# Layout changes by transposing transfers in place of PE transposes, in a decoder layer on eight cores

### What does this kernel compute?

```python
def reference(x, p, positions, norm_g, w_in, ...):
    h = _rmsnorm(x, norm_g[i])
    proj = h @ w_in[i]
    qa, ka, va, za, qg, kg, vg, glr, zg, gate_a, gate_b = jnp.split(proj, split_idx, axis=-1)
    att = _dilated_attention(qa, ka, va, pos, qk_norm_q[i], qk_norm_k[i]).astype(x.dtype)
    y_a = (att * jax.nn.silu(za)) @ w_att_proj[i]
    lin = _gla(qg, kg, vg, glr, gla_gate_w2[i], gla_gate_b[i], gla_norm_g[i]).astype(x.dtype)
    y_b = (lin * jax.nn.silu(zg)) @ w_gla_proj[i]
    y = jax.nn.sigmoid(gate_a) * y_a + jax.nn.sigmoid(gate_b) * y_b
    x = x + y @ w_out[i]
    ple_gate = jax.nn.sigmoid(_rmsnorm(x, ple_norm_g[i]) @ w_ple_gate[i])
    x = x + (p[i] @ w_ple[i]) * ple_gate
    return x
```

### What was edited?

In attention, in the own part of the linear attention and in the last stage, transposes by PE and the copies behind them go, and transposing transfers of SP's queue take their place. Keys and queries of a block are read from `kqn` and land in `kqT`, where DVE scales the query half in place; the attention output goes from `uab` to `uaT`; own keys of the linear attention from `ktT` to `ktk4`. The linear attention's output is stored to DRAM untransposed, straight from `ubb`, and the load that brings it back transposes it. The last stage's normed tiles go from `xn5` to `xnT`. PE keeps the transposes of the normed tokens `x` and of the halo's keys.

```diff
-        self.kT = self.ring("kT", 5, [128, 4, 128], BF16)
-        self.qT = self.ring("qT", 4, [128, 4, 128], BF16)
+        self.kqT = self.ring("kqT", 5, [128, 8, 128], BF16)
+        self.kT = [x[:, 0:4] for x in self.kqT]
+        self.qT = [x[:, 4:8] for x in self.kqT]
...
+    for u in range(16, 32):
+        h = u % 4
+        sp.wait_ge(s["ktT"], u + 1)
+        if u >= 20:
+            sp.wait_ge(s["kd_in%d" % h], 16 * ((u - 16) // 4))
+        if u == 20:
+            sp.wait_ge(s["gt_ps"], 8)
+        if u >= 24:
+            sp.wait_ge(s["kv_ps"], 8 * ((u - 24) // 4) + 8)
+        sp.dma_start_transpose(out=m.ktk4[(u // 4) % 2][:, :, h, :], in_=m.ktT[unit_tile(u)]).then_inc(s["kd_in%d" % h], 16)
...
+    def key_columns(b):
+
+        sp.wait_ge(s["rot"], b.n + 1)
+        if b.n >= 5 and OWN_THROUGH[b.n - 4]:
+            sp.wait_ge(s["scores"], 2 * OWN_THROUGH[b.n - 4])
+        nw = 1 if b.halo else 2
+        sp.dma_start_transpose(out=m.kqT[b.n % 5][:, 0:4 * nw, :],
+                               in_=m.kqn[b.n % 3][:, 0:nw].rearrange("p w h e -> p (w h e)")).then_inc(
+            s["kq_in%d" % (b.n % 3)], 16)
+
+    def out_columns(e):
+        sp.wait_ge(s["uab"], 2 * e.J + 2)
+        sp.dma_start_transpose(out=m.uaT[:, :, e.J * 128:(e.J + 1) * 128],
+                               in_=m.uab[e.J % 2].rearrange("p h e -> p (h e)")).then_inc(s["ua_in%d" % (e.J % 2)], 16)
+
     for i, a, b, c, e in iterations():
+        if e is not None:
+            out_columns(e)
+        if 1 <= i <= NB:
+            key_columns(ALLB[i - 1])
...
-            sp.dma_start(out=m.ubT[:, a.J].rearrange("p c t -> p (c t)"),
-                         in_=m.scru[a.J * 128:(a.J + 1) * 128, :]).then_inc(s["u_in"], 16)
+            sp.dma_start_transpose(out=m.ubT[:, a.J], in_=m.scru[a.J * 128:(a.J + 1) * 128, :]).then_inc(s["u_in"], 16)
...
+    def normed_columns(J):
+
+        sp.wait_ge(s["xm"], J + 1)
+        sp.dma_start_transpose(out=m.xnT[J], in_=m.xn5[J % 2]).then_inc(s["xnT_in%d" % (J % 2)], 16)
...
+        if J >= 4:
+            normed_columns(J - 4)
+    for J in range(NT - 4, NT):
+        normed_columns(J)
...
-    def transposes(b):
-        pvw = m.bankb[3].rearrange("p (w c t) -> p w c t", w=2, t=128)
-        if b.n >= 1:
-            pe.wait_ge(s["kT"], b.n)
-        if b.m >= 1:
-            pe.wait_ge(s["qT"], b.m)
-        if b.d == 1 and b.J >= 3:
-            pe.wait_ge(s["ua"], b.J - 2)
-        pe.wait_ge(s["rot"], b.n + 1)
-        for w in range(1 if b.halo else 2):
-            flat = m.kqn[b.n % 3][:, w].rearrange("p h e -> p (h e)")
-            for c in range(4):
-                t = pe.transpose(out=pvw[:, w, c, :], in_=flat[:, c * 128:(c + 1) * 128], identity=m.ident)
-        t.then_inc(s["tr"], 1)
-
-    def out_transposes(e):
...
-            t = pe.transpose(out=pvt[:, k, :], in_=flat[:, k * 128:(k + 1) * 128], identity=m.ident)
-        t.then_inc(s["ua_tr"], 1)
...
-            pe.wait_ge(s["kT"], b.n + 1)
+            if b.prev_halo:
+                pe.wait_ge(s["kq_in%d" % ((b.n - 1) % 3)], 16 * ((b.n - 1) // 3 + 1))
...
-    def gla_last():
...
-            t = pe.transpose(out=uv[:, c, :], in_=m.ubb[1][:, c * 128:(c + 1) * 128], identity=m.ident)
-        t.then_inc(s["ub_ps"], 1)
...
     def k_transposes(u):
-        bank = (2, 5)[u % 2] if u < 16 else 2
-        tv = m.bankb[bank][:, 0:512].rearrange("p (i t) -> p i t", t=128)
+        tv = m.bankb[(2, 5)[u % 2]][:, 0:512].rearrange("p (i t) -> p i t", t=128)
         pe.wait_ge(s["ktT"], u + 1)
-        if u >= 17:
-            pe.wait_ge(s["ktk"], u)
-        elif u >= 2:
+        if u >= 2:
             pe.wait_ge(s["ktk"], u - 1)
-        if 16 <= u < 20:
-            pe.wait_ge(s["hT"], min(30 + 2 * (u - 16), 32))
         src = m.ktT[unit_tile(u)]
...
-        pe.wait_ge(s["ktk"], 16 + 4 * n + 4)
+        if i == 0:
+            for h in range(4):
+                pe.wait_ge(s["kd_in%d" % h], 16 * (n + 1))
...
-    def out_transposes(j):
-        pe.wait_ge(s["ubb"], 4 * j + 4)
...
-            t = pe.transpose(out=uv[:, c, :], in_=m.ubb[j % 2][:, c * 128:(c + 1) * 128], identity=m.ident)
-        t.then_inc(s["ub_ps"], 1)
 
...
-    def transposes(J):
-        pe.wait_ge(s["xm"], J + 1)
...
-            t = pe.transpose(out=tv[:, c, :], in_=m.xn5[J % 2][:, c * 128:(c + 1) * 128], identity=m.ident)
-        t.then_inc(s["f_tr"], 1)
...
     def gate(J):
-        pe.wait_ge(s["xnT"], J + 1)
+        pe.wait_ge(s["xnT_in%d" % (J % 2)], 16 * (J // 2 + 1))
...
     for J in range(NT):
         out_proj(J)
-        if J >= 2:
-            transposes(J - 2)
-    pe.wait_ge(s["x1"], 30)
+    pe.wait_ge(s["x1"], 28)
     ple(0)
-    transposes(14)
+    gate(0)
     pe.wait_ge(s["x1"], 32)
-    gate(0)
-    transposes(15)
-    pe.wait_ge(s["xnT"], 16)
     for J in range(1, NT):
         ple(J)
...
-                act.wait_ge(s["ub_ps"], j - 1)
+                act.wait_ge(s["u_st%d" % (j % 2)], 16 * (j // 2))
...
-    def transposed(J):
-        act.wait_ge(s["f_tr"], J + 1)
-        tv = m.bankb[4 + J % 2].rearrange("p (c t) -> p c t", t=128)
-        act.activation(out=m.xnT[J], in_=tv, func=AF.Copy).then_inc(s["xnT"], 1)
...
-            v.wait_ge(s["tr"], n - 2)
+            v.wait_ge(s["kq_in%d" % (n % 3)], 16 * (n // 3))
...
-        if b is not None:
-            pvw = m.bankb[3].rearrange("p (w c t) -> p w c t", w=2, t=128)
-            v.wait_ge(s["tr"], b.n + 1)
-            if b.n >= 5 and OWN_THROUGH[b.n - 4]:
-                v.wait_ge(s["scores"], 2 * OWN_THROUGH[b.n - 4])
-            v.tensor_copy(out=m.kT[b.n % 5], in_=pvw[:, 0]).then_inc(s["kT"], 1)
-            if not b.halo:
-                if b.m >= 4:
-                    v.wait_ge(s["scores"], 2 * (b.m - 3))
-                v.tensor_scalar(out=m.qT[b.m % 4], in0=pvw[:, 1], scalar1=m.gprod, scalar2=None, op0=ALU.mult).then_inc(
-                    s["qT"], 1)
+        if b is not None and not b.halo:
+            v.wait_ge(s["kq_in%d" % (b.n % 3)], 16 * (b.n // 3 + 1))
+            v.tensor_scalar(out=m.qT[b.n % 5], in0=m.qT[b.n % 5], scalar1=m.gprod, scalar2=None, op0=ALU.mult).then_inc(
+                s["qT"], 1)
...
-        if e is not None:
-            v.wait_ge(s["ua_tr"], e.J + 1)
-            pvt = m.bankb[3][:, 0:512].rearrange("p (c t) -> p c t", t=128)
-            v.tensor_copy(out=m.uaT[:, :, e.J * 128:(e.J + 1) * 128], in_=pvt).then_inc(s["ua"], 1)
...
+        if 8 <= u < 24:
             v.wait_ge(s["kt_ps"], u - 7)
+        if u >= 24:
+            v.wait_ge(s["kd_in%d" % (u % 4)], 16 * ((u - 24) // 4 + 1))
...
-        if u < 16:
-            dst = m.kd4[u // 4][:, :, h * 128:(h + 1) * 128]
-        else:
-            dst = m.ktk4[(u // 4) % 2][:, :, h, :]
-        if u >= 24:
-            v.wait_ge(s["kv_ps"], 2 * (4 * ((u - 24) // 4) + 4))
-        v.tensor_copy(out=dst, in_=tv).then_inc(s["ktk"], 1)
+        v.tensor_copy(out=m.kd4[u // 4][:, :, h * 128:(h + 1) * 128], in_=tv).then_inc(s["ktk"], 1)
...
-    def out_rows(j):
-        v.wait_ge(s["ub_ps"], j + 1)
-        if j >= 2:
-            v.wait_ge(s["u_st%d" % (j % 2)], 16 * (j // 2))
-        uv = m.bankb[4 if j == 14 else 2].rearrange("p (c t) -> p c t", t=128)
-        v.tensor_copy(out=m.ubst[j % 2], in_=uv).then_inc(s["ubT"], 1)
...
-        pool.wait_ge(s["ubT"], j + 1)
-        pool.dma_start(out=m.scru[j * 128:(j + 1) * 128, :],
-                       in_=m.ubst[j % 2].rearrange("p c t -> p (c t)")).then_inc(s["u_st%d" % (j % 2)], 16)
+        pool.wait_ge(s["ubb"], 4 * j + 4)
+        pool.dma_start(out=m.scru[j * 128:(j + 1) * 128, :], in_=m.ubb[j % 2]).then_inc(s["u_st%d" % (j % 2)], 16)
```

More of the change, by code:

```diff
@@ L263, in sbuf_gla @@
         self.am = [g.rearrange("p (h t) -> p h t", t=128) for g in self.GT]
-        self.ubst = [ubst[:, k] for k in range(2)]
         self.ktk = [self.ktk4[k // 4][:, k % 4] for k in range(8)]
@@ L345 @@
     "v_one", "k_mm", "v_mm", "q_mm", "k_free", "v_free", "q_free", "sqk", "sqq", "ssq", "lnv", "rs", "rt1", "rt2",
-    "gtab", "rot", "tr", "kT", "qT", "scores", "ex", "pv", "pvA_out", "pvB_out", "rl", "uab", "ua_tr", "ua", "gprod",
+    "gtab", "rot", "kq_in0", "kq_in1", "kq_in2", "qT", "scores", "ex", "pv", "pvA_out", "pvB_out", "rl", "uab", "ua_in0", "ua_in1", "gprod",
     "st_out0", "st_out1", "st_out2", "nat_in0", "nat_in1", "nat_in2",
     "u_st0", "u_st1", "u_in", "g_zero", "w2part", "negb", "wglr", "glr_ps", "glr", "glrd", "glrb", "glrc", "lgt_ps", "ef",
-    "sp", "cum", "nr", "ek", "eq", "dec", "k_ps", "q_ps", "ktT", "qtT", "kt_ps", "ktk", "gt_ps", "gt", "s_ps", "u0", "sb0",
-    "U", "Sb", "v_ps", "vg", "att_ps", "am", "kv_ps", "o_ps", "osq", "oln", "ors", "ubb", "ub_ps", "ubT",
+    "sp", "cum", "nr", "ek", "eq", "dec", "k_ps", "q_ps", "ktT", "qtT", "kt_ps", "ktk", "kd_in0", "kd_in1", "kd_in2", "kd_in3", "gt_ps", "gt", "s_ps", "u0", "sb0",
+    "U", "Sb", "v_ps", "vg", "att_ps", "am", "kv_ps", "o_ps", "osq", "oln", "ors", "ubb",
```

(89 more changed lines are left out.)

1 line of the change is left out of this document (removed), and 2 rows, old and new, of the table SIGNALS.

### Where does the old version spend its time?

One profiled execution on the slowest core, in us unless ns is written; L12 is line 12 of the kernel. 1 busy time (PEld: TensorE's weight loads), 2 busy tenths in 40 slices (PEclk: granted clock), 3 DMA queues, 4 the chain that ended last, 5 costly groups with the idle time before them and its releaser, 6 DMA issues.

```text
span 1249.8 us, 24911 instructions; the slowest of 8 cores (1240.6 to 1249.8 us)
## 1 busy us (share of the span) xinstructions
PE 1151.6 (92%) x7456; PEld 605.7 (48%) x7456; DVE 742.1 (59%) x1468; ACT 607.6 (49%) x1387; POOL 78.6 (6%) x121
## 2 busy tenths in 40 slices
PE   2676999889879999999999999979999999999998
PEld 1333444445446666655555555544444444445443
DVE  3889546666776666666666667743333333346665
ACT  2668537667655555556555555533321112135522
POOL 1000000000010000000000000030002111000011
PEclk9889999999899999999999999999999999999999
DMA  8665203310024100023201543190036865014133
GB/s 197 154 143 162 68 1 53 67 43 27 28 60 65 27 14 14 11 47 53 48 19 40 120 103 78 53 98 1 4 99 68 87 82 64 1 51 136 51 131 123
DMA packets 73905, 84.04 MB, mean 67 GB/s; under 512 B 34608, under 2 KB 59440, under 8 KB 73776
## 3 DMA queue, kind: packets, MB, share of 16 engines
q0 software_dynamic: 53472, 42.51, 22.0%
q1 hardware_dynamic: 20304, 39.93, 10.5%
HBM read 95.50 MB, written 16.84 MB: 90 GB/s over the span
## 4 chain that ended last, share of the span: by engine, by line
PE 78%; DVE 10%; issue 6%; ACT 4%; DMA 1%; DVEq 0%; ACTq 0%; POOL 0%; POOLq 0%
PE bank L462 24%; PE bank L914 9%; PE bank L873 7%; PE bank L931 4%; PE bank L909 4%; PE bank L959 4%; PE bank L723 4%; PE bank L513 2%; PE bank L700 2%; PE bank L907 2%; PE bank L480 2%; PE bank L659 2%; PE bank L506 2%; PE bank L507 2%; DVE ubb L1559 1%
## 5 line engine op out<-in xcount | busy, mean ns | idle before, releaser
L462 PE MATMUL bank<-wbuf,hTo 128*128 128x512 bf16 x1152 | 265.9, 380 | 4.7 <-DVE ubst L1568 2.6
L462 PEld LDWEIGHTS bank<-wbuf,hTo 128*128 128x128 bf16 x1152 | 129.3, 119 | 99.7 <-issue 6.1
L1053 ACT ACTIVATE PT<-bank 128x512 bf16<-128x512 f32 x192 | 104.3, 596 | 42.1 <-PE bank L515 41.5
L914 PE MATMUL bank<-hTo,wfc 128*128 128x512 bf16 x512 | 121.0, 379 | 0.0
L1331 DVE TENSOR_REDUCE ssq<-sqs 128x8 f32<-128x512 f32 x117 | 79.9, 682 | 60.7 <-ACT sqs L1042 54.1
L1215 ACT ACTIVATE sg<-bank 128x512 f32<-128x512 f32 x64 | 38.3, 598 | 151.9 <-PE bank L914 151.9
L873 PE MATMUL bank<-hTo,wbuf 128*128 128x512 bf16 x384 | 83.5, 379 | 1.0 <-DVE uaT L1411 0.9
L462 PE MATMUL bank<-wbuf,hTh 128*128 128x512 bf16 x336 | 81.9, 388 | 0.0
L914 PEld LDWEIGHTS bank<-hTo,wfc 128*128 128x128 bf16 x512 | 50.1, 98 | 60.4
L1344 DVE TENSOR_TENSOR tr<-bank,rs 128x128 f32<-128x128 f32 x117 | 34.1, 292 | 70.9 <-ACT rs L1002 62.3
L1681 DVE TENSOR_TENSOR sg<-bank,sg 128x512 f32<-128x512 f32 x32 | 22.1, 691 | 85.3 <-ACT sg L1215 85.3
(11 more groups left out here) (225 smaller groups left out, 2094.3 us busy)
## 6 DMA issues: line engine op xcount, KB each, us to landing
wbuf<-w_in POOLq DMA_DIRECT2D x26, 512.0 KB, 5.7
xt<-xs SPq DMA_DIRECT2D x16, 512.0 KB, 5.2
xr<-xs SPq DMA_DIRECT2D x16, 512.0 KB, 3.5
out<-of POOLq DMA_DIRECT2D x16, 512.0 KB, 2.9
scr<-ost SPq DMA_DIRECT2D x32, 130.0 KB, 2.0
nat<-scr SPq DMA_DIRECT2D x32, 130.0 KB, 2.8
ubst<-xs SPq DMA_DIRECT2D x8, 512.0 KB, 3.7
U<-xs SPq DMA_DIRECT2D x8, 512.0 KB, 4.9
```

What stands on the lines that cost most here:

```text
L462: mm = pe.matmul(m.banks[tile % 3], lhsT=m.hsrc(b.L0, 128, b.d, c), rhs=W[:, c, :], start=(c == 0), stop=(c == 7))
L914: mm = pe.matmul(B[2 * p + 1], lhsT=wt[:, goff + c, :], rhs=m.hTo[:, c, tok], start=(c == 0), stop=(c == 7))
L1053: act.activation(out=m.PT[e % 4], in_=m.banks[4 + which], func=AF.Exp, scale=0.125).then_inc(s["ex"], 1)
```

### How long did it take before?

| what | value |
|---|---|
| median time of 3 runs | 1251.18 us (1251.0 to 1251.74) |
| profiled execution, its own time | 1251.49 us |
| span of the profiled core (the slowest of 8) | 1249.8 us |
| spans of the cores | 1240.6 to 1249.8 us |
| PE busy | 1151.6 us, 92% |
| DVE busy | 742.1 us, 59% |
| ACT busy | 607.6 us, 49% |
| mean granted PE clock, profiled core | 0.982 |
| PE's share of the chain that ended last | 78% |
| DMA | 84.04 MB, 67 GB/s mean |

### What happened to the run time?

New time over old: 0.9917, so faster.

The changed kernel takes 1240.4 us (median of 4 runs, 1239.4 to 1240.9) against 1251.1 us: ratio 0.9917, 95% interval 0.9900 to 0.9934. It is faster by 0.8%, where 3.5% was forecast. In some executions the cores of one die run at a lower granted clock and take longer; these are left out of every figure here, among them two of the four with SP's loads put first and one of the four each with the scaling put later and with keys and queries back on PE. The counts of transposes in the prediction do fit these 69.)

What follows compares the result with a forecast made beforehand. TensorE was taken to bound attention, the linear attention's own part and the last stage. 1251 us minus 57 (49 for transposes, 8 for waits) plus 13 for late transfers gave 1207 us, 8 times in 10 within 1188 to 1262 us.

Steps and rivals of the forecast that it cites:

- The counts of transposes in the prediction: PE transposes removed: 468 keys and queries, 64 attention outputs, 64 own keys, 128 linear-attention outputs, 128 last stage; 69 attention blocks.
- the cost named against it: Latency of the new transfers, mainly in attention's turns: 13 us taken off the gain, 1315 us if landings took 7 us.
- 852 transposes at 58 ns are 49 us: Attention, linear attention's own part and last stage: removed PE transposes save 49 us, nearly all on the path setting the end.
- 8 us of waits go with them: PE waits caused by these layout changes vanish: 5.7 us at own-key transposes plus a few smaller ones, 8 us counted.
- That just fits: Attention's turn: a transposing transfer landing in 3 to 4.5 us fits between rotary result and query scaling, 4.7 us less some 0.4.
- 13 us off for late transfers: Allowance of 13 us for late transfers, fewer overlaps at stage ends and transfers queueing behind each other.
- The estimate of 3 to 4.5 us from issue to landing: Attention's keys and queries: a transposing 256 KB transfer lands in 3 to 4.5 us, a plain one near 2.6 us.
- a slack of 4.3 us: Attention's turn of 7.8 us: 4.7 us from rotary result to scaled query's start, some 0.4 less when the turn shortens.
- The ring of rotary, transfer, scaling and norm: Attention: about 2.9 us plus landing time; 7 us landings make each of 48 turns 9.9 us instead of some 8.
- the strongest way to a slower kernel: Attention transfers landing in 7 us, with 25 us gained elsewhere: kernel about 1315 us; slower given 0.22 overall.

### Why was the prediction wrong?

The change was forecast to take 1207 us and took 1240.4 us. The direction was right, and the cost named against it, transfers that land too late, was part of what came; the size was far off. Main cause: attention lost 532 of PE's transposes, worth 31 us, and yet got 6.7 us longer, because DVE and SP were made to wait, in program order, for the new transfers or for what they read, ahead of work that PE needs next. Two such waits account for 24.8 of these 37.6 us. Each was removed alone; both together were not tried:

- DVE scales the query at the head of its turn and waits there for the transfer. With that wait taken away (the scaling done on constants, so that the queries' gain is left out) the groups of dilation 16 and 4 went from 333.5 to 322.4 us.
- SP issues the loads that bring the first two groups' results back behind its waits for rotary and for the attention output. With these loads issued first, the group of dilation 1 went from 134.5 to 120.9 us and the kernel from 1240.4 to 1223.3 and 1225.5 us.

Step by step:

1. **852 transposes at 58 ns are 49 us, nearly all on the path, and 8 us of waits go with them.** PE's busy time did fall by 44 us. But a slot that PE gives up shortens the kernel only if its next inputs and its free PSUM banks come earlier too. In the last stage they did: 128 transposes are 7.4 us, waits around them 2.6 us more, and the stage got 10.1 us shorter. In the linear attention's own part they did so only in part: about 160 transposes (9.3 us) and 8.3 us of waits for a copy went, but the part got 7.8 us shorter. On core 3 PE then waited 11.1 us for DVE's state update and for the gate's rows (0.7 us for the state there before); that this is the cause was read off the trace, not tested. The busy shares of before (PE 92%, DVE 59%) are means over the kernel and did not show that.

2. **"That just fits", and 13 us off for late transfers.** This is the step that failed, the term that was mis-sized most. Attention should have gained 31 us (532 transposes) and lost 6.7 us: a shortfall of 37.6 us, not some 13. The estimate of 3 to 4.5 us from issue to landing was right for the median, 3.1 us. It was compared with a slack of 4.3 us, and the tail of the landings was left out: in four turns beside weight loads they took 5.5 to 6.1 us, and 9.6 us at worst anywhere. A transfer that is early in most turns gives nothing back for those in which it is late, since DVE's wait holds the norm, the freeing of banks, rotary and the next transfer.

3. **The ring of rotary, transfer, scaling and norm** was named as the strongest way to a slower kernel, at a landing of 7 us in every turn. The ring exists (the chain that ended last runs through the transfers for 54% of the stretch from 380 to 412 us), but only some turns are bound by it. Without DVE's wait in it, 11.1 of the 19.5 us that 336 transposes should give came back. Of the other 8.4 us, the trace of that run shows 6.0 us as waits of PE for DVE's norm to free a bank (15.3 us in the changed kernel, the slowest core of each); that this is the cause was read off, not tested. Moving the scaling 5 us later in DVE's turn was no cure: DVE's wait for transfers went from 41.0 to 1.8 us, PE then waited 31.6 us for the scaling, and the kernel took 1264.7 us.

4. **What the prediction did not see at all** is that SP's program order now chains loads that had nothing to do with the transposes. Before, the loads of the first groups' results waited only for their buffer and, at the start, for the stores of these results. In the changed loop they stand behind the waits for rotary and for the attention output, and the group of dilation 1 got longer by 6.7 us where 196 transposes at 58 ns should have taken 11.4 us off: 18.1 us lost. Issuing the loads first gave 13.7 us of it back. What the remaining 4.4 us are was not tested.

5. **Nor did it count the clock.** Where PE waits long, its granted clock can fall, and the work behind the wait is slower: after the longest wait for those loads (8.3 us) PE ran at 0.50 of its full clock. In the group of dilation 1 the granted clock was 1.00 on every core before, 0.94 to 0.96 after, and 0.97 to 1.00 with the loads issued first. By estimate from windows of 1 us that is 5.1 us of the 18.1 us, of which 4.3 us are within the 13.7; in the first two groups it is 1.5 us of the 11.1. No run changed the clock alone.

6. **The cores drifted apart.** Before, all eight took 333.4 to 333.5 us and 127.8 to 127.9 us in the two parts of attention; after, 330.3 to 337.9 and 132.1 to 139.4 us. With keys and queries back on PE the first part was 333.4 to 333.5 us again on every core. The metric is the slowest core, so of 15.9 us gained on the mean core it kept 11.

The transfers of keys and queries are thus not worthless: with the loads issued first the kernel (1223.3 and 1225.5 us) is about level with the one that has keys and queries on PE (1224.6 to 1229.0 us). As ordered in the change, they are worse by 14 to 15 us than PE's transposes.

### What carries over to other kernels?

When work moves from an engine to a transfer, list every wait that the new transfer puts into the program order of the queue that issues it and of the engine that consumes it, and ask what stands behind that wait; here removing one such wait gave 11.1 us and removing the other 13.7 us, while the whole change gained 10.7 us. Compare the slack with the longest landing beside the other traffic of that stretch, not with the median. And price removed slots of the busiest engine by the stage: in the last stage they returned in full (10.1 us), in the linear attention's own part less than half (7.8 of 17.6 us). Where the busiest engine begins to wait, look at its granted clock as well.

The Trainium skill's page "DMA: Bandwidth & Descriptors" advises in its "Rules for kernel authors" to issue a DMA early and to wait on its semaphore late. The run without DVE's wait agrees: the same transfers, waited for by PE half a turn later, held it 0.7 us in all on the slowest core.

### What did the runs show of the hardware?

A transposing transfer keeps SP's queue busy longer than a plain one. Issues of the changed kernel on SP's queue in the group of dilation 1 (start us, us on the queue); `kqT` are keys and queries, `uaT` the attention output, `hTh` the linear attention's output and `nat` the first groups' results:

```profile
725.46 1.22 SPq L419 DMA_TRANSPOSE kqT<-kqn  x1
726.77 1.00 SPq L440 DMA_DIRECT2D nat<-scr  x2
727.83 1.22 SPq L448 DMA_TRANSPOSE hTh<-scru  x1
729.14 1.19 SPq L425 DMA_TRANSPOSE uaT<-uab  x1
```

About 1.2 us each, against 0.5 us for a plain load of 130 KB, and as long for `uaT` (128 KB) as for `kqT` (256 KB). At worst one transposing issue took 2.7 us in that group.

The same 256 KB from DRAM landed later when they were transposed: `hTh<-scru` took 3.2 us in the median before (this line) and 4.4 us after, in a busier stretch:

```profile
hTh<-scru SPq DMA_DIRECT2D x16, 256.0 KB, 3.2
```

SP's queue moved 63.67 MB instead of 39.93 MB, and its packets took 24.9% instead of 10.5% of the time of 16 engines: the extra 23.7 MB are 8.4 GB/s per engine (23.7 MB in 16 x (308.4 - 131.2) us), the plain traffic of before 19 GB/s. With the 4.2 MB of `hTh<-scru`, plain before, counted among the transposed, the estimate is about 9 GB/s. The extra bytes went in small packets: 111,008 packets more for 23.7 MB, about 0.2 KB each, against 39.93 MB in 20,304 packets (2 KB each) before. How much of the lower rate is sharing with other queues was not tested. The Trainium skill, "Advanced Engine Details and Errata", section "X-Bar Transpose (TRN2)", has transposing DMAs as fast as regular ones; the traces here, with 3.2 against 4.4 us and 8.4 against 19 GB/s, don't bear that out, and the measurement decides for this kernel, though no run held the other traffic the same.
